# An expert loop whose next rows are turned by VectorE, with gate times sigmoid as one function

## What was changed

The normed rows are also written to a second table in HBM whose columns are permuted and cut in quarters of 256. GpSimd gathers a block's rows as four quarters, each placed on other partitions, and VectorE turns them in 32 x 32 squares with one transpose of 128 x 1024; ScalarE and VectorE then make high and low parts from SBUF in one instruction each. TensorE's transposes of the next rows go. The first block keeps its transposes. The gate's two ScalarE functions and VectorE's product become one function (Gelu_apprx_sigmoid) of the unclamped gate, whose result is capped at the value for the limit; the +1 of `up` moves into its bias. The gate and up chunks are read as 128 consecutive rows instead of every eighth. The diff, cut to its core:

```diff
+        quarters = xs.rearrange("p (b d) -> p b d", b=NQ)
+        rows_raw = r1[:, 2 * D:3 * D]
...
-                    src = w_gate_up[0][bass.ds(e, 1)].rearrange("o (p k) n -> p (o k) n", p=P)[:, c, :]
+                    src = w_gate_up[0][bass.ds(e, 1)].rearrange("o (k p) n -> p (o k) n", p=P)[:, c, :]
...
+            for b in range(NB - 1):
+                sp.wait_ge(rows_laid, b + 1)
+                sp.dma_start(hq_v[:, b, :], kept[b]).then_inc(quarters_out, 16)
+            for half in range(2):
+                sp.wait_ge(rows_laid, NB + half)
+                sp.dma_start(hq_v[:, NB - 1, D // 2 * half:D // 2 * half + D // 2], kept_last[half]).then_inc(quarters_out, 16)
...
-            def next_rows(g, half):
-                if half == 0:
-                    pe.wait_ge(xs_in, 16 * g + 32)
-                    pe.wait_ge(turned_read, FIRST_ROWS if isinstance(g, int) and g == 0 else tile(g, ACT1))
-                turn_rows(half)
...
-                    if k == 3:
-                        next_rows(g, 0)
-                        next_rows(g, 1)
...
+            def keep_rows(b):
+                nc.scalar.activation(kept[b].rearrange("p (a k i) -> p a k i", a=NQ, k=KD),
+                                     h2[:, b, :].rearrange("p (k a i) -> p a k i", a=NQ, k=KD),
+                                     ACT.Copy).then_inc(rows_laid, 1)
+            sc.wait_ge(h2_d, 2)
+            sc.wait_ge(bias_kept, 16 * 6)
+            keep_rows(0)
...
+            keep_rows(1)
+            keep_rows(2)
+            for half in range(2):
+                nc.scalar.activation(kept_last[half].rearrange("p (a k i) -> p a k i", a=2, k=KD),
+                                     h2[:, NB - 1, :].rearrange("p (k h a i) -> p h a k i", h=2, a=2, k=KD)[:, half],
+                                     ACT.Copy).then_inc(rows_laid, 1)
...
+            def rows(g, units, later):
+                if units is not None:
+                    sc.wait_ge(used, units)
+                sc.wait_ge(rows_turned, later)
+                nc.scalar.activation(xTh, rows_raw.rearrange("p (k n) -> p k n", n=P), ACT.Copy).then_inc(rows_hi, 1)
             def sigmoid(g, half, gate_bank=bk_A):
                 sc.wait_ge(used, unit_base(g) + 15)
                 if not isinstance(g, int) or g > 0:
                     sc.wait_ge(act_ok, 2 * g + half)
-                nc.scalar.activation(sgb[half], ps[:, gate_bank + half, :], ACT.Relu, scale=-1.0,
-                                     bias=stat[:, 24:25]).then_inc(gate_clamped, 1)
-                sc.wait_ge(gate_clamped, 2 * g + half + 1)
-                nc.scalar.activation(sgb[half], sgb[half], ACT.Sigmoid, scale=-ALPHA,
-                                     bias=stat[:, 25:26]).then_inc(sigmoid_ok, 1)
+                nc.scalar.activation(sgb[half], ps[:, gate_bank + half, :], ACT.Gelu_apprx_sigmoid).then_inc(sigmoid_ok, 1)
...
+            sc.wait_ge(quarters_out, 16 * (NB + 1))
             for c in range(XUN // 2, 8):
                 split_expert(0, c)
             split_expert(1, 0)
-            turned(0, ROWS0, xTh[:, 0:4, :], bk_T)
+            rows(0, None, 1)
...
-                turned(g, ROWS0, xTh[:, 0:4, :], bk_T)
-                turned(g, ROWS1, xTh[:, 4:8, :], bk_T + 1)
+                rows(g, unit_base(g) + 16, g + 1)
...
-            def gate_part(g, half):
-                ve.wait_ge(sigmoid_ok, 2 * g + (half + 1))
-                nc.vector.scalar_tensor_tensor(sgb[half], ps[:, bk_A + half, :], LIMIT, sgb[half], ALU.min,
-                                               ALU.mult).then_inc(gate_up_ok, 1)
             def up_part(g, half):
                 ve.wait_ge(used, unit_base(g) + 16)
                 ve.wait_ge(act_ok, 2 * g + (half + 1))
-                nc.vector.tensor_scalar(u1b, ps[:, bk_B + half, :], LIMIT, -LIMIT, ALU.min,
+                nc.vector.tensor_scalar(u1b, ps[:, bk_B + half, :], 1.0 + LIMIT, 1.0 - LIMIT, ALU.min,
                                         ALU.max).then_inc(up_clamped, 1)
                 ve.wait_ge(up_clamped, 2 * g + (half + 1))
-                ve.wait_ge(gate_up_ok, 2 * g + (half + 1))
-                ve.wait_ge(turned_pe, tile(g, ACT0 + half))
-                nc.vector.scalar_tensor_tensor(act[:, half, :], u1b, 1.0, sgb[half], ALU.add,
+                ve.wait_ge(sigmoid_ok, 2 * g + (half + 3))
+                ve.wait_ge(turned_pe, tile(g, half))
+                nc.vector.scalar_tensor_tensor(act[:, half, :], sgb[half], GATE_TOP, u1b, ALU.min,
                                                ALU.mult).then_inc(act_ok, 1)
...
+            def turn_rows(g):
+                ve.wait_ge(xs_in, 16 + 16 * NQ * g)
+                if not isinstance(g, int) or g > 1:
+                    ve.wait_ge(rows_lo, g - 1)
+                nc.vector.transpose(rows_raw.rearrange("p (k b j) -> p k b j", k=KD, b=NQ),
+                                    quarters.rearrange("p b (k i) -> p k b i", k=KD)).then_inc(rows_turned, 1)
+            def rest_of_rows(g):
+                ve.wait_ge(rows_hi, g)
+                nc.vector.tensor_tensor(xTl, rows_raw.rearrange("p (k n) -> p k n", n=P), xTh.bitcast(F32),
+                                        ALU.subtract).then_inc(rows_lo, 1)
...
+                    if c == 7:
+                        turn_rows(g + 1)
                     if c in (10, 11):
-                        gate_part(g, c - 10)
                         up_part(g, c - 10)
-                turned(g, ROWS0, xTh[:, 0:4, :], xTl[:, 0:4, :], bk_T)
-                turned(g, ROWS1, xTh[:, 4:8, :], xTl[:, 4:8, :], bk_T + 1)
+                rest_of_rows(g + 1)
...
+            def gather_quarters(kept):
+                for part in range(NQ):
+                    nc.gpsimd.indirect_dma_start(
+                        out=quarters[:, part, :], out_offset=None, in_=h2_quarters,
+                        in_offset=bass.IndirectOffsetOnAxis(ap=quarter_at[:, kept, part:part + 1], axis=0),
+                        bounds_check=last_quarter, oob_is_err=False).then_inc(xs_in, 16)
...
             def gather_next(g):
-                gp.wait_ge(turned_pe, tile(g, BEGIN))
-                nc.gpsimd.tensor_copy(uix[:, 0:1], slots[:, bass.ds(g + 3, 1), 0]).then_inc(column_ok, 1)
+                gp.wait_ge(rows_turned, g)
+                nc.gpsimd.tensor_copy(quarter_at[:, EARLY - 1, :], quarter_rows[:, bass.ds(g + 1, 1), :].rearrange(
+                    "p o b -> p (o b)")).then_inc(column_ok, 1)
                 gp.wait_ge(column_ok, g)
                 gp.sem_inc(gp_step, 1)
-                gather()
+                gather_quarters(EARLY - 1)
```

More of the change, by code:

```diff
@@ L39 @@
 ALPHA = 1.702
+GATE_TOP = LIMIT / (1.0 + math.exp(-ALPHA * LIMIT))
 EPS = 1e-6
@@ L63 @@
 NREC = NB * TOPK
-C_END = C_REC + NREC
+NQ = 4
+C_PART = C_REC + NREC
+C_QUARTER = C_PART + NQ
+C_SAME = C_QUARTER + 1
+C_END = C_SAME + P
+QW = D // NQ
+PQ = P // NQ
 FILL = 11
@@ L90, in constants @@
     c[:, C_SPARE] = S + p
+    c[:, C_QUARTER] = p // PQ
+    c[:, C_PART:C_PART + NQ] = p[:, None] // PQ == np.arange(NQ)[None, :]
+    c[:, C_SAME:C_SAME + P] = p[:, None] % PQ == p[None, :] % PQ
     return c
@@ L235, in hybrid_block @@
         stat = sb("stat", [P, 32 + 4 * NB])
-        uix = sb("uix", [P, 5], U32)
+        by_part = sb("by_part", [P, NQ * (EARLY - 1)])
+        uix = sb("uix", [P, 3], U32)
+        quarter_at = sb("quarter_at", [P, EARLY, NQ], U32)
         rec = sb("rec", [P, NREC, 2], U32)
@@ L306, in hybrid_block @@
         brow = r3[:, D:D + D // 2].bitcast(BF16)
+        quarter_slots = r3[:, 3 * D:3 * D + 2 * NQ * NCOL].bitcast(U32).rearrange("p (b c i) -> p b c i", b=NQ, i=2)
+        quarter_rows = r3[:, 3 * D + 2 * NQ * NCOL:3 * D + 3 * NQ * NCOL].bitcast(U32).rearrange(
+            "p (c b) -> p c b", b=NQ)
         cu = work[:, 0:1024].rearrange("p (m s) -> p m s", m=2)
@@ L328, in hybrid_block @@
         warm = r3[:, 0:256].bitcast(BF16)
+        kept = [r3[:, 0:D], r3[:, D + D // 2:2 * D + D // 2], work[:, 1536:1536 + D]]
+        kept_last = [r3[:, 2 * D + D // 2:3 * D], work[:, 3584:4096]]
         bk_A, bk_B, bk_D, bk_T = 0, 2, 4, 6
@@ L391, in hybrid_block @@
         xs_in = sem("xs_in")
-        gate_clamped, up_clamped, gate_up_ok, sigmoid_ok = [sem(n) for n in ("gate_clamped", "up_clamped", "gate_up_ok", "sigmoid_ok")]
-        first_gate_ok = sem("first_gate_ok")
+        rows_turned, rows_hi, rows_lo = sem("rows_turned"), sem("rows_hi"), sem("rows_lo")
+        quarter_rows_ok = sem("quarter_rows_ok")
+        early_parts, early_quarters, early_quarters_ok = [
+            sem(n) for n in ("early_parts", "early_quarters", "early_quarters_ok")]
+        rows_laid, quarters_out = sem("rows_laid"), sem("quarters_out")
+        up_clamped, sigmoid_ok = sem("up_clamped"), sem("sigmoid_ok")
         act_ok = sem("act_ok")
@@ L402, in hybrid_block, with tile, hi_tile @@
         all_stored = sem("all_stored")
-        BEGIN, ACT0, ACT1, ROWS0, ROWS1 = range(5)
```

(107 more changed lines are left out.)

47 lines of the change are left out of this document (19 added, 28 removed).

## What the kernel has to compute

```python
def expert_block(args):
    xb, e = args
    gu = xb @ w_gate_up[e] + b_gate_up[e]
    gate, up = gu[:, :D_EXPERT], gu[:, D_EXPERT:]
    gate = jnp.minimum(gate, SWIGLU_LIMIT)
    up = jnp.clip(up, -SWIGLU_LIMIT, SWIGLU_LIMIT)
    act = (up + 1) * (gate * jax.nn.sigmoid(SWIGLU_ALPHA * gate))
    return act @ w_down[e] + b_down[e]
```

## Baseline

| what | value |
|---|---|
| time, median of 3 (lowest to highest) | 1658.29 us (1657.36 to 1659.4) |
| profiled execution: its time, its span | 1659.49 us, 1656.6 us |
| busy over the span: TensorE, VectorE, ScalarE, GpSimd | 1622.7, 1349.5, 1096.6, 302.4 us |
| from 1000 to 1200 us: TensorE, VectorE, ScalarE busy | 200.00, 187.90, 159.75 us |
| the same stretch: granted clock, DMA share, GB/s | 1.00, 1.00, 381 |
| chain that ended last, by engine | TensorE 94%, VectorE 3%, ScalarE 1% |

### One profiled run, no edit

How to read it: one execution, slowest core, us unless ns; L and a number is a source line. 1 busy time by engine, 2 the same in 40 slices (tenths; PEclk the granted TensorE clock), 3 DMA queues, 4 the chain that set the end, 5 groups by cost and what they waited for, 6 DMA issues and landing times.

```text
span 1656.6 us, 24749 instructions
## 1 busy us (share of the span) xinstructions
PE 1622.7 (98%) x8080; PEld 1341.8 (81%) x8080; DVE 1349.5 (81%) x1098; ACT 1096.6 (66%) x1002; POOL 302.4 (18%) x204
## 2 busy tenths in 40 slices
PE   8999999999988999999999999999999999999996
PEld 6797777888887788888888888888888888888885
DVE  6974555423658999999999999999999999999995
ACT  5433444322355787877887877887778878778874
POOL 0000000401006623412311112211112211112110
PEclk9999999999998999999999999999999999999999
DMA  8331222432449899999999999999999999999994
GB/s 246 111 102 51 77 77 77 131 102 87 156 175 355 321 363 393 380 389 373 367 382 387 384 383 375 364 383 386 392 378 371 366 384 385 386 377 372 376 385 126
DMA packets 115017, 483.41 MB, mean 292 GB/s; under 512 B 13371, under 2 KB 56599, under 8 KB 65687
## 3 DMA queue, kind: packets, MB, share of 16 engines
q1 hardware_dynamic: 103892, 454.43, 70.4%
q0 software_dynamic: 11088, 28.48, 8.1%
HBM read 469.51 MB, written 22.26 MB: 297 GB/s over the span
## 4 chain that ended last, share of the span: by engine, by line
PE 94%; DVE 3%; ACT 1%; issue 1%; DMA 0%; POOLq 0%; SPq 0%; ACTq 0%; DVEq 0%
PE ps L624 29%; PE ps L626 29%; PE ps L625 29%; PE ps L852 2%; PE ps L846 2%; DVE work L1405 2%; PE ps L733 1%; PE ps L753 1%; PE ps L742 1%; PE ps L882 1%; PE ps L888 0%; DMA r<-in_x 0%; PE ps L857 0%; DVE r L1413 0%; ACT zT L979 0%
## 5 line engine op out<-in xcount | busy, mean ns | idle before, releaser
L1281 DVE TENSOR_TENSOR zT<-raw,zT 128x2048 fp32r<-128x2048 f32 x96 | 217.9, 2296 | 49.4 <-ACT zT L979 49.4
L1281 DVE TENSOR_TENSOR zT<-more_raw,zT 128x2048 fp32r<-128x2048 f32 x96 | 219.9, 2291 | 13.1 <-ACT zT L979 12.9
L1281 DVE TENSOR_TENSOR w_lo<-raw,w_hi 128x2048 fp32r<-128x2048 f32 x96 | 219.3, 2288 | 4.3 <-ACT w_hi L979 1.2
L979 ACT ACTIVATE w_hi<-raw 128x2048 fp32r<-128x2048 f32 x96 | 184.2, 1919 | 53.0 <-PE ps L626 53.0
L1281 DVE TENSOR_TENSOR w_lo<-more_raw,w_hi 128x2048 fp32r<-128x2048 f32 x96 | 217.7, 2294 | 1.3 <-ACT w_hi L979 0.4
L624 PE MATMUL ps<-zT,xT 128*128 128x512 f32 x512 | 202.8, 396 | 1.1 <-DVE zT L1281 1.1
L979 ACT ACTIVATE zT<-more_raw 128x2048 fp32r<-128x2048 f32 x96 | 183.5, 1911 | 26.9 <-PE ps L626 26.9
L624 PE MATMUL ps<-w_hi,xT 128*128 128x512 f32 x512 | 199.6, 390 | 1.5 <-DVE xT L1537 1.0
L626 PE MATMUL ps<-zT,xT 128*128 128x512 f32 x512 | 199.6, 390 | 0.0
L625 PE MATMUL ps<-zT,xT 128*128 128x512 f32 x512 | 199.5, 390 | 0.0
L626 PE MATMUL ps<-w_hi,xT 128*128 128x512 f32 x512 | 199.3, 389 | 0.0
(11 more groups left out here) (265 smaller groups left out, 3285.0 us busy)
## 6 DMA issues: line engine op xcount, KB each, us to landing
more_raw<-in_w_gate_up SPq DMA_DIRECT2D x129, 1024.0 KB, 8.1
raw<-in_w_gate_up SPq DMA_DIRECT2D x127, 1024.0 KB, 8.7
raw<-in_w_down SPq DMA_DIRECT2D x65, 1024.0 KB, 8.5
more_raw<-in_w_down SPq DMA_DIRECT2D x63, 1024.0 KB, 7.9
raw<-in_w_in SPq DMA_DIRECT2D x29, 1024.0 KB, 5.4
r<-in_x SPq DMA_DIRECT2D x8, 512.0 KB, 6.3
raw<-in_w_branch_conv SPq DMA_DIRECT2D x4, 1024.0 KB, 4.9
raw<-in_w_out SPq DMA_DIRECT2D x4, 1024.0 KB, 5.0
```

The source lines that it names most:

```text
L979: nc.scalar.activation(expert_pair(0, c), chunk, ACT.Copy).then_inc(split_hi, 2)
L1281: nc.vector.tensor_tensor(expert_pair(1, c), chunk, expert_pair(0, c).bitcast(F32), ALU.subtract).then_inc(split_lo, 2)
```

## Expected

The prediction took TensorE to bound the expert loop: 1658 us, less 33 for the transposes, plus 5 for the table and 11 for the late gather, about 1641 us; it predicted 1640 us, 8 times in 10 between 1616 and 1674.

## Measured

New time over old: 1.0133, so slower.

The kernel after takes 1679.49 us (median of 4 runs, 1678.77 to 1682.72) against 1658.85 us before, 20.6 us more. The measured ratio is 1.0133, with a 95% interval of 1.012 to 1.0146 (the two medians by themselves stand 1.0124 to 1). The profiled execution took 1679.06 us and its span is 1676.7 us, 20.1 us longer than the span of before.

The account below looks back on a forecast made before the run.

Parts of the forecast that it names:

- TensorE bounds the loop, and the transposes lie on its path: Expert loop: TensorE always busy, 35.27 us per turn; eight transposes of 1.05 us leave it, 33 us over 31 next blocks.
- VectorE can follow: Expert loop: with products and subtractions swapped for one subtraction and one transpose, VectorE needs about 33 of 35.27 us.
- The late gather gives back 0.3 to 0.4 us per block: Expert loop: four gather issues take 9.1 us instead of 2.28, VectorE may wait at its transpose; some 11 us lost.
- Laying the table costs some 5 us: Before the first block: laying and storing the permuted table of rows was to add some 5 us.
- A DMA share of 1.00: DMA engines: already at a share of 1.00, with gather packets a quarter as long; named against the gain, no separate size.
- The way to the other side: Expert loop: last quarter lands late, VectorE carries its wait into the splits; 35.6 us per block, about 1674 us; slower: 0.3.

## Review

### Why the prediction was wrong

It forecast about 1640 us, faster by 1.1%; the kernel took 1679.49 us, 20.6 us more than before and above even the slowest case that was worked out, 1674 us. The transposes that went saved about 25 us. The main cause is two delays that together cost more than that, and both were priced far too low. The rows, gathered in four issues, reach VectorE so late that the 30 full blocks take about 29 us above what TensorE needs (11 were forecast). And the first block's scatter comes 18.8 us later, as ScalarE and GpSimd wait for the table's stores and GpSimd has more to issue (5 were forecast for the table). With one gather of whole rows and no table the kernel took 1651.26 us, below the 1658.56 us of the kernel before beside it.

- **TensorE bounds the loop, and the transposes lie on its path: right, but oversized.** The term was 1.05 us per block, the busy time of eight transposes. That time overlaps the next matmul: from the first transpose's start to the next matmul's start the trace of before has 0.81 us:

```profile
1024.29 1.05 PE L846 MATMUL ps<-cst,r 128*128 128x128 f32 x8
1025.10 0.48 PE L624 MATMUL ps<-zT,oT 128*128 128x512 f32 x1
```

  The blocks that nothing else holds take 34.44 us after and 35.27 us before, so the term is 0.83 us, 25 us over the loop instead of 33.

- **VectorE can follow: right as to its work.** Its transpose of 128x1024 took 1.24 us and its subtraction 1.22 us, against estimates of 1.15 us each. With one gather per block, half of two chunks not loaded and no table, every block from the sixth to the twenty-sixth took 34.42 to 34.48 us with the same VectorE work.

- **The late gather gives back 0.3 to 0.4 us per block: right mechanism, but the step that missed by most.** The blocks give back about 0.97 us, 35.41 against 34.44 us, 29 us in place of 11. The 0.3 to 0.4 us had no working behind it; VectorE was credited with up to 2.5 us to spare per block, and what it still owes behind its wait was not counted. Timeline of the kernel after, one block (GpSimd, then VectorE):

```profile
1018.54 1.63 POOL L1840 DMA_INDIRECT out<-r,uix  x1 [21.01 <-issue]
1019.61 2.16 POOL L1826 COPY quarter_at<-r 128x4 uint32 x1
1022.57 2.30 POOL L1729 DMA_INDIRECT r<-expert_inputs_by_quarter,quarter_at  x1 [0.80 <-POOL quarter_at L1826]
1025.18 1.01 POOL L1729 DMA_INDIRECT r<-expert_inputs_by_quarter,quarter_at  x1 [0.31 <-issue]
1026.49 1.91 POOL L1729 DMA_INDIRECT r<-expert_inputs_by_quarter,quarter_at  x1 [0.30 <-issue]
1028.71 1.90 POOL L1729 DMA_INDIRECT r<-expert_inputs_by_quarter,quarter_at  x1 [0.30 <-issue]
...
1035.43 1.25 DVE L1616 STREAM_TRANSPOSE r<-r 128x1024 f32<-128x1024 f32 x1 [1.29 <-DMA r<-expert_inputs_by_quarter,quarter_at]
...
1049.48 2.28 DVE L1320 TENSOR_TENSOR w_lo<-more_raw,w_hi 128x2048 fp32r<-128x2048 f32 x1
```

  The rows are free for VectorE 16.9 us after the scatter's issue, 1.29 us too late. The issues themselves were no dearer than forecast (8.0 us against 9.1). But behind its wait VectorE has no slack left: it still owes four chunks, two activations, the rows' subtraction and the next block's first chunk, which ends at 1051.76 us, and TensorE's first matmul of that block starts at 1051.82 us, 1.16 us late. This happens in about every second block, so most intervals alternate between 34.4 and 35.8 us. From the first scatter on TensorE waits 19 times for such a low part, 21.7 us in all, which is most of the 29 us. The longest interval, 37.56 us, has the same cause enlarged: GpSimd stands still for 4.38 us between the second and the third quarter, for no reason that the trace shows, and VectorE waits 3.45 us:

```profile
1376.90 1.01 POOL L1729 DMA_INDIRECT r<-expert_inputs_by_quarter,quarter_at  x1 [0.31 <-issue]
1382.29 1.47 POOL L1729 DMA_INDIRECT r<-expert_inputs_by_quarter,quarter_at  x1 [4.38 <-issue]
```

  With one gather of whole rows in place of four quarters the 31 intervals took 1060.61 us instead of 1074.74. With 1 MB per block less to transfer and four gathers the wait stayed (1682.87 us), so the load of the weights, as far as this lowers it (DMA share 0.94 to 0.97), is not what delays the rows. The delay comes with the split into four, whose last issue starts 6.1 us after the first. A quarter's rows are also a quarter as long, and no run parted the four issues from the shorter rows.

  The Trainium skill, DMA: Bandwidth & Descriptors, section on the anatomy of one DMA on the GpSimd path, fits a DMA issued there as 2.0 us plus its bytes at 436 GB/s, by which a quarter of 128 KB is an estimated 2.3 us. In this trace the last quarter's issue starts at 1028.71 us and VectorE is released at 1035.43 us, 6.7 us later; the measurement decides.

- **Laying the table costs some 5 us: wrong, the start lost 18.8 us.** Only the table's own work was priced, and GpSimd's additional issues ahead of the loop were not in the sum at all. ScalarE and GpSimd wait for the table's stores in program order, and what stands behind them is late as well. ScalarE waited 8.2 us ahead of a split. GpSimd's first quarters went out at 521.9 us, where its gather before went out at 510.6: 11.3 us. GpSimd then had six more indirect issues ahead of the slot table, another 6.7 us, so ScalarE stood 14.7 us for the first block's scale with the next splits behind it. TensorE waited 16.4 us in four stretches, and after three of them ran for a while with matmuls 0.43 us apart instead of 0.227, at a granted clock of 0.50 to 0.54, the lower of its two levels. Without the table the first scatter came 8.8 us earlier, with one gather 4.3 us, with both 15.2 us; there most of what is left is a wait of GpSimd for the records of the quarters' index columns (the first block's index and scale come 8.3 us after the request for the slot table, 5.0 before). That both bring more than the sum shows already in GpSimd's request for the slot table, 8.1, 3.6 and 17.8 us earlier; why was not followed.

  The Trainium skill, TensorE: Matmul & The Clock Gate, section "Wait — 56ns, not 53.3ns?", has matmuls of 512 columns start every 426.7 ns at 1.2 GHz and every 215.7 ns at 2.4 GHz. The 0.43 us agrees; at the granted clock of 1.00 this kernel's matmuls are 0.227 us apart, and there the measurement decides.

- **What was not in the sum: the floor that the weights set.** A DMA share of 1.00 was noted, but no floor was worked out from it. With the two faults removed (one gather, no table) the kernel took 1651.26 us. Its sixth to twelfth blocks turned in 34.4 to 34.6 us; from the tenth on ScalarE waited for weight chunks in every block, and from the thirteenth on a block took about 35.05 us. Not loading 1 MB per block brought 1639.65 us. So of the 0.83 us that TensorE gave up, the weights leave some 0.2 us in the long run. In the kernel after this floor hardly shows, since the late rows hold the loop above it: ScalarE waits for weights in three of its blocks.

- **The way to the other side** that was named, the last quarter so late that VectorE carries its wait into the splits, at 35.6 us per block and 1674 us in all, is what happened in the loop (35.41 us). A slower kernel was given a chance of 0.3; the start came on top.

In sum, over 30 full blocks and the start: -25 us from the transposes, +29 us by which the blocks exceed 34.44 us, +18.8 us from the start, -2.2 us at the end, which is the 20.1 us measured to within a microsecond. The 29 us are what the mean of the blocks leaves, and so no independent check; 21.7 us of them are seen as TensorE's waits. What the one gate function and the rows' new order in the weight chunks did by themselves was not tried; the loop without the other faults shows no cost of theirs.

### What to carry to other kernels

A preparation that engines wait for in program order costs more than its own work, as the wait also delays everything that is queued behind it: follow each waiting engine to the next thing that TensorE needs. Before splitting one gather into four, place the last issue and its landing in the block's timeline and count what the consuming engine still owes after it; here a wait of 1.29 us held TensorE for 1.16 us. And where the DMA engines are busy throughout, work out what the loop can gain before the transfer sets the pace, by taking bytes away as an experiment.

### What was not expected of the hardware

- In the loop an indirect DMA of 128 rows of 1 KB took GpSimd 1.0 to 2.3 us to issue (mean 1.66 us), one of 4 KB rows before 2.28 us, with 0.3 us between two: four quarter gathers held it 8.0 us (1022.57 to 1030.61) where one whole gather took 2.28.
- With one gather per block and no table the loop ran for nine blocks before ScalarE first waited for a weight chunk, and for twelve before the blocks settled at about 35.05 us; a window early in the loop would have missed the floor that the weights set. That the first blocks live on a lead of the transfers is the likely reading; no run tried it.
- Removing six of the eight TensorE transposes from the kernel before, on an engine that is busy all the time, gave 0.2 us per block of the 0.67 us by which the time from the transposes' start to the next matmul shrank there (0.81 to 0.14 us): the next wait, for a split that ScalarE starts late, was already in place.
